# The last K/V quarter, the context and the first attention steps of a transformer layer, in a new order

### What is the reference?

```python
# c (2, 2048) conditions; x (2, 4096, 2048); ctx (2, 256, 2048)
mod   = (silu(c) @ w_ada + b_ada)          # 6 rows of 2048: shift, scale, gate (mixer), shift, scale, gate (MLP)
h     = x * (1 + mod[1]) + mod[0]
h_ctx = ctx * (1 + mod_c[1]) + mod_c[0]    # context, with the modulation of c_ctx
q, k, v, u, g = split(h @ w_in)            # 1024, 256, 256, 1024, 1024 columns
k_ctx, v_ctx  = split(h_ctx @ w_in[:, 1024:1536])
q, k  = rope(q), rope(k)
# 8 query heads on 2 key heads; window of 128 tokens on either side, 256 context keys, a sink logit
attn  = softmax([q k_window, q k_ctx, sink]) @ [v_window, v_ctx]
gm    = gelu(u) * (w_s @ layer_norm(gelu(g)) + b_s)     # 128-token chunks, 8 heads
mix   = concat(attn, gm) @ w_out
x     = layer_norm(2 ** 0.25 * x + mod[2] * mix)
ff    = relu((x * (1 + mod[4]) + mod[3]) @ w_ff1) ** 2 @ w_ff2
out   = layer_norm(2 ** 0.25 * x + mod[5] * ff)
```

### Which lines change?

The context's scaling and its K and V products move from behind the stage into the last K/V quarter, with ctxT and the rotation tables laid out contiguously and ctxT loaded ahead of that quarter. Of the last quarter's 23 partial products the first 8 stay in place and the other 15 become main products of steps 0 to 5. The pairs are reordered, the main and side work of the steps is laid out anew (conditioning blocks 14 to 19 now inside the steps, step 22 without a main product), and the rows of x are loaded later, from step 20 on, behind the mixing. Copies move between ScalarE and VectorE. The core of the diff:

```diff
-        HCT = [mk("B", 8192 + k * 512, BF16, [CTX]) for k in range(16)]
...
-        GZ += [CAT[:, 0:8, 896:1024], CAT[:, 0:8, 768:896]]
+        GZ += [QT[:, 2, :, :], QT[:, 3, :, :]]
+        HCT = [mk("D", place["PM0"] + k * 512, BF16, [CTX]) for k in range(16)]
...
-              ("ada", 7, 1), ("ada", 3, 0), ("win", 1, 0), ("win", 4, 1), ("ada", 12, 2), ("ada", 13, 3), ("win", 5, 2),
-              ("win", 6, 3), ("ada", 14, 0), ("ada", 8, 0), ("wout", 0, 0), ("wout", 1, 2), ("ada", 9, 3), ("ada", 15, 1),
-              ("ada", 10, 3), ("ada", 11, 1), ("ada", 16, 3), ("wout", 2, 1), ("wout", 3, 0), ("ada", 17, 3), ("ada", 18, 2),
-              ("ada", 19, 3), ("ff1", 0, 2), ("ff1", 1, 1), ("ada", 20, 0), ("ada", 21, 0),
+              ("ada", 7, 1), ("ada", 3, 0), ("win", 1, 0), ("ada", 12, 2), ("win", 4, 1), ("ada", 14, 2), ("ada", 13, 3),
+              ("ada", 15, 2), ("win", 6, 3), ("win", 5, 2), ("ada", 16, 0), ("ada", 8, 1), ("ada", 17, 0), ("wout", 0, 1),
+              ("ada", 9, 0), ("wout", 1, 2), ("ada", 18, 3), ("ada", 19, 0), ("wout", 2, 3), ("ada", 10, 0), ("ada", 11, 0),
+              ("wout", 3, 0), ("ff1", 1, 1), ("ff1", 0, 2), ("ada", 20, 0), ("ada", 21, 0),
...
-        PAIRS = [(hk, t, p) for t in range(NT) for hk in range(2) for p in range(2)]
+        PAIRS = [(hk, t, p) for hk in range(2) for t in range(4) for p in range(2)]
+        PAIRS += [(hk, t, p) for t in range(4, NT) for hk in range(2) for p in range(2)]
         NP = len(PAIRS)
         MAINS = [PSB[4], PSB[6], PSB[7]]
-        FILL = {k: [("q", t)] for k, t in ((0, 0), (1, 1), (2, 2), (3, 3), (6, 4), (7, 5), (8, 6), (9, 7))}
-        FILL.update({4: [("u", 4, 0)], 5: [("u", 5, 0)], 10: [("u", 6, 0)], 11: [("u", 7, 0)]})
-        FILL.update({12 + t: [("g", 2 * t), ("g", 2 * t + 1)] for t in range(NT)})
-        FILL.update({20: [("u", 4, 1), ("u", 5, 1)], 21: [("u", 6, 1), ("u", 7, 1)]})
-        FILL.update({22 + i: [("out", i // 4, (1, 2, 3, 0)[i % 4])] for i in range(8)})
-        FILL.update({30: [("out", 0, 4)], 31: [("out", 1, 4)], 32: [("out", 0, 5)], 33: [("out", 0, 6)], 34: [("out", 1, 5)]})
+
+
+        def halves(f):
+            return [(f, 0)], [(f, 1)]
+
+        def whole(*fs):
+            return [(f, h) for f in fs for h in ((None,) if f[0] in ("lq", "lu") else (0, 1))]
+
+        FILL = {0: (whole(("lq", 1), ("lq", 2)), whole(("lq", 3))), 1: (whole(("lq", 4), ("lq", 5)), whole(("lq", 6), ("lq", 7)))}
+        FILL.update({2 + m: (whole(("lu", m, 0), ("lu", m, 1)), whole(("q", m))) for m in range(4)})
+        FILL.update({6 + i: halves(("q", 4 + i)) for i in range(4)})
+        FILL.update({10 + 2 * tg + i: (whole(("u", 4 + 2 * i, tg)), whole(("u", 5 + 2 * i, tg))) for tg in range(2) for i in range(2)})
+        FILL.update({14 + t: (whole(("g", 2 * t)), whole(("g", 2 * t + 1))) for t in range(NT)})
+        FILL[22] = ([], [])
+        FILL.update({23 + i: halves(("out", i // 4, (1, 2, 3, 0)[i % 4])) for i in range(8)})
+        FILL.update({31 + i: halves(f) for i, f in enumerate([("out", 0, 4), ("out", 1, 4), ("out", 0, 5), ("out", 0, 6)])})
         NSTEP = 35
-        FILLS = [f for k in range(NSTEP) for f in FILL[k]]
+        FILLS = [f for k in range(NSTEP) for f, h in FILL[k][0] + FILL[k][1] if h != 1]
+        ENDED = [len([0 for j in range(k + 1) for f, h in FILL[j][0] + FILL[j][1] if h != 1]) for k in range(NSTEP)]
         MAIN = {f: MAINS[i % 3] for i, f in enumerate(FILLS)}
-        GELU = {6: FILL[4] + FILL[5], 12: FILL[10] + FILL[11], 21: FILL[20], 22: FILL[21]}
-        GELU.update({13 + t: FILL[12 + t] for t in range(NT)})
-        Q_ROPE = {4: 2, 5: 3, 10: 4, 12: 5, 13: 6, 14: 7}
-        K_ROPE = {4: 4, 5: 5, 10: 6, 11: 7, 12: 8, 13: 9}
-        Q_FLIP = {0: (0, 1), 1: (1, 0), 2: (1, 1), 3: (1, 2), 4: (1, 3), 5: (0, 2), 6: (0, 3), 7: (1, 4), 8: (1, 5), 9: (1, 6),
-                  10: (1, 7), 11: (0, 4), 13: (0, 5), 14: (0, 6), 15: (0, 7)}
-        K_FLIP = {k + 1: t for k, t in K_ROPE.items()}
-        QR_I = {ct: i for i, ct in enumerate([(0, 0), (0, 1), (1, 0), (1, 1), (1, 2), (1, 3), (0, 2), (0, 3), (1, 4), (1, 5), (1, 6),
-                                              (1, 7), (0, 4), (0, 5), (0, 6), (0, 7)])}
-        QR_T = sorted(QR_I, key=QR_I.get)
-        SIDE = {4: ("ada", 12), 6: ("ada", 13), 13: ("ada", 14), 16: ("ada", 8), 17: ("gate", 8), 28: ("ada", 15),
-                30: ("ada", 10), 31: ("gate", 10)}
-        SIDE.update({18 + i: ("mix", 0, 2 * i + 1) for i in range(4)})
-        SIDE.update({22: ("mix", 1, 1), 23: ("mix", 1, 3), 24: ("mix", 1, 5), 25: ("mix", 1, 6), 26: ("mix", 1, 7)})
-        BESIDE = {16: ("bb", 0), 17: ("bb", 1), 22: ("mix", 1, 0), 23: ("mix", 1, 2), 24: ("mix", 1, 4), 25: ("ada", 9), 26: ("gate", 9)}
-        BESIDE.update({18 + i: ("mix", 0, 2 * i) for i in range(4)})
+        GELU = {4: [("ua", 0), ("ua", 1)], 6: [("ua", 2), ("ua", 3)]}
+        GELU.update({11 + i: [f for f, h in FILL[10 + i][0] + FILL[10 + i][1] if h == 1] for i in range(12)})
+        Q_ROPE = {0: 1, 1: 2, 4: 3, 10: 4, 11: 5, 12: 6, 13: 7}
+        K_ROPE = {1: 3, 3: 4, 5: 5, 10: 6, 11: 7, 12: 8, 13: 9}
+        Q_FLIP = {1: (0, 1), 2: (0, 2), 3: (1, 0), 4: (1, 1), 5: (0, 3), 6: (1, 2), 7: (1, 3), 8: (1, 4), 9: (1, 5), 10: (1, 6),
+                  11: (1, 7), 12: (0, 4), 13: (0, 5), 14: (0, 6), 15: (0, 7)}
+        K_FLIP = {1: 3, 3: 4, 5: 5, 11: 6, 12: 7, 13: 8, 14: 9}
+        QR_T = [(0, 0), (0, 1), (0, 2), (1, 0), (1, 1), (0, 3), (1, 2), (1, 3), (1, 4), (1, 5), (1, 6), (1, 7), (0, 4), (0, 5), (0, 6), (0, 7)]
+        QR_I = {ct: i for i, ct in enumerate(QR_T)}
+        SIDE = {3: ("ada", 12), 6: ("ada", 14), 8: ("ada", 13), 10: ("ada", 15), 15: ("ada", 16), 16: ("ada", 8), 18: ("ada", 17),
+                23: ("ada", 9), 24: ("gate", 9), 26: ("ada", 18), 29: ("ada", 19), 31: ("ada", 10)}
+        SIDE.update({19 + i: ("mix", 0, 2 * i + 1) for i in range(4)})
+        BESIDE = {16: ("bb", 0), 17: ("bb", 1), 18: ("gate", 8)}
+        BESIDE.update({19 + i: ("mix", 0, 2 * i) for i in range(4)})
+        BESIDE.update({23 + h: ("mix", 1, h) for h in range(8)})
...
-            e.wait_ge(*t_g.at(5))
+            e.wait_ge(*t_g.at(13))
             load_x(1)
-            e.wait_ge(*t_u.at(7, 1))
+            e.wait_ge(*t_mix.at(0, 5))
             load_x(2)
+            e.wait_ge(*t_mix.at(1, 0))
             load_x(3)
-            e.wait_ge(*s_z.at(7))
+            e.wait_ge(*t_mix.at(1, 1))
             load_x(0)
+            e.wait_ge(*t_mix.at(1, 4))
             load_x(4)
...
                 load_w("ada", 4 + s)
                 load_w("ada", s)
+                if s == 3:
+                    e.wait_ge(*t_ada.at(7))
+                    e.dma_start(out=CT, in_=ctxT.rearrange("p (k t) -> p k t", k=16)).then_inc(*d_ctx.up(0))
                 e.dma_start(out=wt("win", 2)[:, 4 * s:4 * s + 4, :], in_=part(2, s)).then_inc(*d_kv[s].up(0))
                 for k in range(4 * s, 4 * s + 4):
                     load_xT(k)
                 if s == 3:
-                    e.dma_start(out=ROPEC, in_=ropeC.rearrange("(t p) d -> p t d", p=128)).then_inc(*d_rop.up(0))
-                    e.dma_start(out=ROPES, in_=ropeS.rearrange("(t p) d -> p t d", p=128)).then_inc(*d_rop.up(1))
+                    e.dma_start(out=ROPEC, in_=ropeC.rearrange("p (t d) -> p t d", d=128)).then_inc(*d_rop.up(0))
+                    e.dma_start(out=ROPES, in_=ropeS.rearrange("p (t d) -> p t d", d=128)).then_inc(*d_rop.up(1))
                 if s > 0:
                     e.wait_ge(*t_os.at(s - 1, "q", 7))
                 e.dma_start(out=WSQ, in_=part(0, s)).then_inc(*d_qs[s].up(0))
+                if s == 0:
+                    e.dma_start(out=IDB, in_=ident).then_inc(*d_id.up(0))
+                if s == 3:
+                    e.dma_start(out=NEG, in_=masks.rearrange("p (a b c) -> p a b c", a=3, b=2)).then_inc(*d_neg.up(0))
+                    load_w("win", 1)
                 if s > 0:
                     e.wait_ge(*t_os.at(s - 1, "u", 3, 1))
                 e.dma_start(out=WSU, in_=part(3, s)).then_inc(*d_us[s].up(0))
-                if s == 0:
-                    e.dma_start(out=IDB, in_=ident).then_inc(*d_id.up(0))
-            e.wait_ge(*t_ada.at(7))
-            e.dma_start(out=CT, in_=ctxT.rearrange("(k p) t -> p k t", p=128)).then_inc(*d_ctx.up(0))
-            e.dma_start(out=NEG, in_=masks.rearrange("p (a b c) -> p a b c", a=3, b=2)).then_inc(*d_neg.up(0))
-            first = [(kind, i) for kind, i, s in WQ].index(("win", 1))
+            first = [(kind, i) for kind, i, s in WQ].index(("ada", 12))
             for kind, i, s in WQ[first:]:
                 if (kind, i) == ("win", 4):
-                    e.wait_ge(*s_hct.at(9))
                     e.wait_ge(*v_hct.at(15))
+                if (kind, i) == ("ada", 12):
+                    e.wait_ge(*t_os.at(3, "kv", 9))
...
                 for kk in range(4):
                     k = 4 * s + kk
+                    if k == 12:
```

(236 more changed lines are left out.)

141 lines of the change are left out of this document (59 added, 82 removed).

### Where does the old version spend its time?

How to read it: one execution, slowest core, us unless ns; L and a number is a source line. 1 busy time by engine, 2 the same in 40 slices (tenths; PEclk the granted TensorE clock), 3 DMA queues, 4 the chain that set the end, 5 groups by cost and what they waited for, 6 DMA issues and landing times.

```text
span 1491.3 us, 21568 instructions; the slowest of 8 cores (1485.8 to 1491.3 us)
## 1 busy us (share of the span) xinstructions
PE 1350.4 (91%) x8038; PEld 650.2 (44%) x8038; DVE 654.9 (44%) x1071; ACT 355.9 (24%) x660; POOL 56.4 (4%) x103
## 2 busy tenths in 40 slices
PE   0777488999889899999999999999999999999996
PEld 0333255554445345444444444444444444444442
DVE  0244265766675555842443222433222333212677
ACT  0200056776645017321000111000111000111332
POOL 1111000000000000000000000000000000000000
PEclk9987799999999999999999999999999999999998
DMA  9999998553966999599424324325335235239322
GB/s 160 189 206 205 240 155 135 114 121 66 179 166 133 199 170 202 118 161 171 93 57 90 80 57 97 73 57 105 65 63 107 57 64 106 57 71 162 107 85 85
DMA packets 23845, 180.03 MB, mean 121 GB/s; under 512 B 3200, under 2 KB 7552, under 8 KB 13504
## 3 DMA queue, kind: packets, MB, share of 16 engines
q0 software_dynamic: 16624, 155.42, 56.1%
q1 hardware_dynamic: 7120, 23.23, 4.3%
HBM read 311.26 MB, written 8.39 MB: 214 GB/s over the span
## 4 chain that ended last, share of the span: by engine, by line
PE 73%; DMA 17%; DVE 5%; issue 3%; ACT 2%; POOL 0%; DVEq 0%; ACTq 0%; SPq 0%; POOLq 0%
PE ps L573 43%; PE sc L573 22%; DMA regB<-xT 8%; DMA regA<-ropeS 3%; DMA regW<-w_ada 3%; DMA regW<-w_ff 2%; PE ps L579 2%; PE ps L619 2%; DVE regD L1332 1%; DVE regA L1179 1%; ACT regD L936 1%; PE ps L733 1%; DVE regD L1171 1%; PE sc L714 1%; DVE regC L1171 0%
## 5 line engine op out<-in xcount | busy, mean ns | idle before, releaser
L573 PE MATMUL ps<-regC,regW 128*128 128x512 bf16 x1344 | 294.8, 379 | 1.5 <-DMA regW<-w_ff 1.5
L573 PEld LDWEIGHTS ps<-regC,regW 128*128 128x128 bf16 x1344 | 131.4, 98 | 161.5 <-issue 4.7
L573 PE MATMUL sc<-regC,regW 128*128 128x512 bf16 x768 | 169.4, 379 | 0.6 <-ACT regC L936 0.6
L936 ACT ACTIVATE regD<-sc 128x512 f32<-128x512 f32 x48 | 28.7, 597 | 463.1 <-PE sc L573 463.1
L573 PE MATMUL ps<-regW,regB 128*128 128x512 bf16 x576 | 136.1, 379 | 1.8 <-DMA regW<-w_ff 1.8
L936 ACT ACTIVATE regD<-ps 128x512 f32<-128x512 f32 (+1 forms) x126 | 80.0, 635 | 235.4 <-PE ps L573 223.5
L573 PE MATMUL ps<-regW 128*128 128x512 bf16 x576 | 136.1, 379 | 0.0
L1171 DVE TENSOR_TENSOR regD<-ps,regD 128x512 f32<-128x512 f32 (+2 forms) x106 | 69.4, 656 | 140.8 <-PE ps L573 135.0
L1171 DVE TENSOR_TENSOR regW<-regD 128x512 bf16<-128x512 f32 x64 | 44.3, 692 | 179.6 <-ACT regD L936 179.6
L573 PEld LDWEIGHTS sc<-regC,regW 128*128 128x128 bf16 x768 | 74.7, 98 | 92.1 <-issue 2.4
L573 PE MATMUL ps<-regW,regC 128*128 128x512 bf16 x384 | 94.3, 398 | 7.7 <-DMA regW<-w_out 4.0
(11 more groups left out here) (159 smaller groups left out, 1372.6 us busy)
## 6 DMA issues: line engine op xcount, KB each, us to landing
regW<-w_ff POOLq DMA_DIRECT2D x31, 2048.0 KB, 13.1
regW<-w_ada POOLq DMA_DIRECT2D x24, 2048.0 KB, 22.9
regW<-w_in POOLq DMA_DIRECT2D x4, 2048.0 KB, 17.2
regA<-x_tm SPq DMA_DIRECT2D x8, 1024.0 KB, 10.8
regW<-w_out POOLq DMA_DIRECT2D x4, 2048.0 KB, 17.0
regB<-xT POOLq DMA_DIRECT2D x12, 640.0 KB, 39.4
y<-regA SPq DMA_DIRECT2D x7, 1024.0 KB, 3.9
regC<-w_in POOLq DMA_DIRECT2D x8, 512.0 KB, 32.1
```

What stands on the lines that cost most here:

```text
L573: ins = te.matmul(out, lhsT=lhs, rhs=rhs, start=(first and i == 0), stop=(last and i == len(pairs) - 1))
L936: return s.activation(out=out, in_=src, func=func, **kw)
```

### How fast was the old version?

| | |
|---|---|
| median of 3 runs | 1489.98 us (1488.89 to 1490.26) |
| the profiled execution | 1492.87 us; span of its slowest core 1491.3 us |
| spans of the 8 cores | 1485.8 to 1491.3 us |
| TensorE busy | 1350.4 us (91% of the span) |
| VectorE, ScalarE busy | 654.9 us (44%), 355.9 us (24%) |

### What was predicted before the run?

The prediction took transfers to bound the start, a ring of maximum, exponential and transposes the early attention steps, and TensorE to be nearly full behind the stretch. Terms: 5 + 6 + 2 - 2 - 1 = 10 us less, 1480 us, range 1468 to 1493.

### Did it help?

Run time went up by 1.2%.

The kernel after took 1507.43 us (median; the fastest run 1506.58), the kernel before 1490.12 us on the same chip: 1.0117 times as long, 95% interval 1.0094 to 1.0140. The change made the kernel slower by 17 us, where 10 us less were forecast. (Runs in which one die ran at a lower granted clock, which happened with both kernels, are left out of these ratios.)

A forecast was written before the change was run, and what follows sets the result against it.

The forecast's parts named there:

- The start: Up to the first scores, bound by transfers: scores near 200 us instead of 212.7, yet nothing gained or 1 us lost.
- The first steps: Early attention steps, 187 to 262 us, some 10 us idle: last sums and projections fill half, 5 us gained.
- The conditioning blocks: From 487 to 600 us, transfers saturated: blocks 14 to 19 move ahead to shares of 0.41 to 0.91, 6 us back.
- The mixing: Mixing steps, with short waits on VectorE of 6.6 us in six: the reordering takes perhaps 2 us of them.
- Step 22 without a main product: At step 22, which no longer has a main product: a cost of 2 us.
- The late rows of x: Rows of x, loaded later, stall VectorE and its banks; part of the strongest way to slower, 1497 us; slower 0.17.
- the start's chain: ctxT, scaling, context, quarter, rotations exposed at low clock, 150 to 187 us; part of the way to 1497 us; slower 0.17.

### Why was the prediction wrong?

The forecast was 10 us less, 1480 us; the kernel took 1507.4, 17 us more. The main cause is a rotation that is done twice. In steps 2 to 5 (each step treats one pair of heads of a 128-token block) the new schedule rotates four heads of Q, 2.2 us of VectorE work, once for each half of a product that it makes at one go. With the rotation done once, and nothing else changed, the kernel took 1498.9 us, 1.0047 times the kernel before (1.0033 to 1.0062) instead of 1.0117 (1.0094 to 1.0140): 0.70 of the 1.17 per cent, or 0.4 to 1.0 by the two intervals. That is about 10 of the 27 us between forecast and result. The rest lies in terms of the forecast that did not come either.

**The start: right within 2 us.** It was forecast that ctxT would land at 167 us, that the first scores would come near 200 instead of 212.7 with 13.6 us of last sums (the last quarter's partial products that moved into the steps) still to do, and that the start would so bring nothing or lose 1 us. ctxT landed at 167.1, and the first maximum over a step's scores came at 201.5 by the median of the cores instead of 214.2, 12.7 us sooner. With the last sums put back ahead of the steps it came at 217.0, so the start by itself lost 1 to 3 us. The context's matmuls did not come cheap in their gap: the 32 of the keys took 6.34 us at the lower clock level, not 3.66 as before.

**The first steps: the step that failed.** "Last sums and projections fill half: 5 us" was the forecast for 187 to 262 us, half of the 10 us in which TensorE had been idle there. Instead the stretch from the maximum of step 0 to that of step 6 grew from 37.8 to 65.7 us, of which 6.7 us are work that came in (13.6 us of last sums less two products of u of 3.45 us). The other 21 are idle time, which rose from 2.9 to 17.7 us by the median, and a granted clock that fell from 1.00 to 0.87. I had counted only what TensorE would be given to fill its gaps, and not what VectorE would be given in the same steps. Its list was longer by the last sums, which the diff says plainly, and by the second rotation, which the diff says too, in a loop over halves that I took for a loop over products. The rotation done once brought the stretch to 56.1 us. The last sums themselves are neutral: with all of them back in the quarter, Q's products of steps 2 to 5 in two halves and the rotation so done once, the kernel took 1.0055 times the time before (1.0035 to 1.0074), against 1.0047 with them in the steps. So even without the slip the forecast 5 us would not have come. With the rotation once, step 6 still began 4.2 us later than before (257.2 instead of 253.0 us) with the two products of u yet to do, and step 10 to 14, which got these, took 5.4 us more. All of TensorE's waits over 0.2 us from 196 to 262 us, 14.7 us, then ended with VectorE. Nor do main products set the length of the first steps: with the sums put back, steps 0 and 1 had none and took 5.4 and 5.7 us, where before, with a product of Q each, they had taken 4.7 and 5.7.

**VectorE's order: a suspicion of mine that did not hold.** The copy of the attention output and the maximum over the scores reach their turn in VectorE's list 3 to 4 us late. Put ahead of the last sums, with the rotation once, they left the kernel at 1.0047, the same.

**The conditioning blocks: a gain came, the price was not counted.** Six us were forecast from moving blocks 14 to 19 out of a stretch in which the transfer engines are saturated. From step 31 to the end the kernel won 14.9 us by the median. The work behind step 31 is nearly the same (three block products of 1.0 us fewer, one product of w_out of 3.45 us more). TensorE's idle time there fell from 31.1 to 22.6 us by the median, 6 us of it waits for weights (10.7 to 4.3), and the mean granted clock rose from 0.989 to 0.994, some 5 us by estimate. No run moved the blocks alone, and the weights of w_out and w_ff and the rows of x were put in a new order too, so what share is theirs is not shown. The price: the slots of these blocks are freed by the steps themselves. Block 13 could be asked for only when a gelu of step 6 had read the accumulators in its slot, and came late in step 8; on the slowest core that step took 11.7 instead of 6.2 us, on the fastest 6.8, which is part of why the cores now end 12.2 us apart instead of 5.5. From 275 to 350 us, where these loads now fall, the transfer share was 0.98 to 1.02; the forecast had taken the 0.41 to 0.91 of the kernel before. With block 13 used one step later the wait went from step 8 and came in step 9. With it used three steps later and the rotation once, step 6 to 10 took 27.7 instead of 33.6 us, but a wait of 7.3 us for a weight of g came instead, whose load stood behind it, with 10 us more from step 10 to 14 and 1511.4 us in all. So the first move of this one block won about 1 us, and the second lost 12.

**The mixing: nothing came.** Two us were forecast from VectorE's short waits in the spatial mixing, 6.6 us in six pieces. Step 14 to 22 did fall by 5.3 us, and its idle time from 8.8 to 3.7. But the waits had only moved: the kernel after has 8.4 us in seven, all behind the maximum of step 22, and step 22 to 31 rose by 6.8 us. From step 14 to 31 it is 150.4 us before and 151.1 after, with 1.4 us less work. That the sign was right in the first part is luck.

**Step 22 without a main product** was put at 2 us. The interval that begins with its maximum grew from 8.2 to 11.3 us by the median; on the slowest core its idle time rose from 1.7 to 3.5 us and the granted clock fell from 1.00 to 0.57.

**The late rows of x**, named in the forecast as the way to slower together with the start's chain, did no harm: on the slowest core no wait of VectorE for them is recorded from 400 to 500 us. Behind step 31 it waits 7.7 us for two of them, where it waited 9.6 us before.

**What is left with the rotation once**, 0.47 per cent or 7 us, is a balance. Step 14 begins 16.9 us later than before (329.5 instead of 312.6 us): 4.2 us up to step 6, 7.9 from step 6 to 10 with one block product more in it, 5.4 from step 10 to 14 with the two products of u (medians taken one by one). Step 14 to 31 takes 149.9 us instead of 150.4, and 12.3 us come back behind step 31. No run parts the first three further, and that stays open.

### What carries over to other kernels?

Before a new schedule is judged by what it fills on the engine that bounds, count each engine's instructions of every form in the stretch and set them against the old ones: 12 pairs of rotation products in place of 8 stood in one filter of the timeline. A list of halves has to be consumed as halves; the results do not tell, only the time does. A load that waits for a slot belongs to the schedule of whatever empties the slot; move the use of one block and the loads queued behind it move too.
